# Seven of eight blocks of the first four w_out tiles, moved into the last attention step

## The edit

`begin_output(j)` computes blocks 0 to 6 of tile j of the first 256 output columns into PSUM bank j, and leaves the accumulation open. It is called for j = 0 ahead of the last step's transposes, for j = 1 between these transposes and the last values product, and for j = 2 and 3 behind it. The three fillers of this step and the eight behind it are gone. In the product stage the first four tiles add only the last block.

```diff
                 if t == 5:
                     pe.wait_ge(s_yg, heads_made(NU - 1, 0))
-                if t == 7:
+                stay_awake(nc, chip, 6, count)
+
+            def begin_output(j):
+                if j == 0:
                     pe.wait_ge(s_add, 2 * NT * NU)
-                stay_awake(nc, chip, 0 if t == 7 else 6, count)
+                    pe.wait_ge(s_back, 32 * (NU - 1))
+                    pe.wait_ge(ws.split, 1)
+                for i, k in enumerate(column_block(u) for u in range(NU - 1)):
+                    mm3(nc, chip.ps[:, j, 0:CH], m.yt.at(slice(None), k, slice(j * P, j * P + P)),
+                        ws.bufs[0].at(slice(None), k, slice(None)), i == 0, False)
...
+                    elif t < 7:
+                        keep_going(t, 3)
                     else:
-                        keep_going(t, 3)
+                        begin_output(0)
                     transposes(g)
...
                     elif t < 6:
                         keep_going(t, 2)
+                    elif t == 7:
+                        begin_output(1)
...
-            stay_awake(nc, chip, 0, 8)
+            begin_output(2)
+            begin_output(3)
...
-            def tile(out, n, b, j):
-                for k in range(KT):
+            def tile(out, n, b, j, blocks=range(KT)):
+                for k in blocks:
                     last = mm3(nc, out, yt.at(slice(None), k, slice(j * P, j * P + P)),
-                               ws.bufs[b].at(slice(None), k, slice(None)), k == 0, k == KT - 1)
+                               ws.bufs[b].at(slice(None), k, slice(None)), k == 0, k == blocks[-1])
...
-                tile(chip.ps[:, u % 4, 0:CH], n, n, j).then_inc(s_mm, 1)
+                blocks = (column_block(len(UNITS) - 1),) if u < 4 else range(KT)
+                tile(chip.ps[:, u % 4, 0:CH], n, n, j, blocks).then_inc(s_mm, 1)
```

## The program it belongs to

```python
yb = neighbourhood_attention(qb, kb, vb, na_rpb[i]) * jax.nn.silu(zb)
y = jnp.einsum('bse,ed->bsd', jnp.concatenate([ya, yb], axis=-1), w_out[i])
x = x + y
gate = jax.nn.sigmoid(jnp.einsum('bsd,de->bse', x, w_ple_gate[i]))
x = x + gate * jnp.einsum('bsp,pd->bsd', p[i], w_ple_proj[i])
```

## Baseline

| | before |
|---|---|
| median of three runs | 3211.34 us |
| profiled execution, own time | 3213.44 us |
| its span | 3211.6 us |
| mean granted clock of TensorE | 0.994 |
| TensorE matmul busy | 3131.0 us, 97% |
| VectorE busy | 2052.9 us, 64% |
| GpSimd busy | 1429.8 us, 45% |
| ScalarE busy | 1055.1 us, 33% |

### Profiler output for the unedited kernel

One profiled execution on the slowest core, in us unless ns is written; L12 is line 12 of the kernel. 1 busy time (PEld: TensorE's weight loads), 2 busy tenths in 40 slices (PEclk: granted clock), 3 DMA queues, 4 the chain that ended last, 5 costly groups with the idle time before them and its releaser, 6 DMA issues.

```text
span 3211.6 us, 52104 instructions
## 1 busy us (share of the span) xinstructions
PE 3131.0 (97%) x19410; PEld 2725.5 (85%) x19410; DVE 2052.9 (64%) x3796; ACT 1055.1 (33%) x2049; POOL 1429.8 (45%) x1207
## 2 busy tenths in 40 slices
PE   8999999989998999999999999999999999999998
PEld 8898989979997888888888888988889888888886
DVE  4757575755789312587777775555553777777766
ACT  3545454541123211332222221544341422222221
POOL 5434344415644233665555544411104755555543
PEclk9999999999999999999999999999999999999999
DMA  6211201043111211111111111000002011111111
GB/s 195 77 55 40 65 27 60 31 176 92 67 34 47 60 52 40 66 53 52 52 52 52 52 52 63 8 21 17 17 14 99 27 53 52 52 52 52 52 52 53
DMA packets 181832, 179.62 MB, mean 56 GB/s; under 512 B 50235, under 2 KB 163067, under 8 KB 181499
## 3 DMA queue, kind: packets, MB, share of 16 engines
q1 hardware_dynamic: 181566, 177.02, 17.3%
q10 hardware_dynamic: 96, 0.26, 0.0%
HBM read 160.12 MB, written 22.38 MB: 57 GB/s over the span
## 4 chain that ended last, share of the span: by engine, by line
PE 62%; DVE 2%; ACT 1%; issue 1%; POOL 1%; POOLq 0%; DVEq 0%; ACTq 0%
PE banks L2658 16%; PE banks L79 13%; PE banks L81 13%; PE banks L80 13%; PE banks L3475 2%; PE banks L3452 1%; PE banks L215 1%; PE banks L3409 0%; PE banks L3410 0%; POOL x L183 0%; PE banks L3391 0%; PE banks L3418 0%; POOL rstd L178 0%; ACT x L199 0%; DVE x L2895 0%
## 5 line engine op out<-in xcount | busy, mean ns | idle before, releaser
L2895 DVE TENSOR_TENSOR x<-x,banks 128x512 f32<-128x512 f32 x784 | 523.3, 687 | 241.6 <-PE banks L2658 233.1
L79 PE MATMUL banks<-winbuf_hi,xt_hi 128*128 128x256 f32 x1024 | 302.2, 295 | 11.8 <-ACT qkn L921 5.8
L81 PE MATMUL banks<-winbuf_hi,xt_lo 128*128 128x256 f32 x1024 | 290.1, 283 | 0.0
L80 PE MATMUL banks<-winbuf_lo,xt_hi 128*128 128x256 f32 x1024 | 290.0, 283 | 0.0
L79 PEld LDWEIGHTS banks<-winbuf_hi,xt_hi 128*128 128x128 f32 x1024 | 196.2, 192 | 33.4 <-issue 12.8
L79 PE MATMUL banks<-h1t_hi,f1w_buf_hi 128*128 128x512 f32 x512 | 199.6, 390 | 1.6 <-issue 1.6
L79 PE MATMUL banks<-h3t_hi,f2w_buf_hi 128*128 128x512 f32 x512 | 199.5, 390 | 1.6 <-issue 1.6
L81 PE MATMUL banks<-h1t_hi,f1w_buf_lo 128*128 128x512 f32 x512 | 199.2, 389 | 0.0
L81 PE MATMUL banks<-h3t_hi,f2w_buf_lo 128*128 128x512 f32 x512 | 199.2, 389 | 0.0
L80 PE MATMUL banks<-h3t_lo,f2w_buf_hi 128*128 128x512 f32 x512 | 199.2, 389 | 0.0
L80 PE MATMUL banks<-h1t_lo,f1w_buf_hi 128*128 128x512 f32 x512 | 199.2, 389 | 0.0
(11 more groups left out here) (545 smaller groups left out, 9408.1 us busy)
## 6 DMA issues: line engine op xcount, KB each, us to landing
f1w_raw<-in_w_ff SPq DMA_DIRECT2D x32, 1024.0 KB, 5.2
f2w_raw<-in_w_ff SPq DMA_DIRECT2D x32, 1024.0 KB, 5.1
winraw<-in_w_in SPq DMA_DIRECT2D x128, 128.0 KB, 3.3
gluw_raw<-in_ssm_w_glu SPq DMA_DIRECT2D x14, 512.0 KB, 4.2
x<-in_x SPq DMA_DIRECT2D x8, 512.0 KB, 6.3
wow_raw<-in_w_out SPq DMA_DIRECT2D x4, 1024.0 KB, 5.8
x<-in_x SPq DMA_DIRECT2D x1, 4096.0 KB, 13.8
gew_raw<-in_w_ple_gate SPq DMA_DIRECT2D x4, 1024.0 KB, 5.0
```

What stands on the lines that cost most here:

```text
L79: nc.tensor.matmul(out, a.hi, b.hi, start=start, stop=False)
L80: nc.tensor.matmul(out, a.hi, b.lo, start=False, stop=False)
L81: return nc.tensor.matmul(out, a.lo, b.hi, start=False, stop=stop)
L2895: nc.vector.tensor_tensor(xx, xx, chip.ps[:, 4 + 2 * (p % 2) + g, :], ALU.add).then_inc(s_acc, 1)
```

## Timing with the edit

About level: a run takes 0.18% more time than it did.

The changed kernel takes 3218.03 us at the median of 19 runs, against 3211.55 us for the kernel before beside it: a ratio of 1.0018, with a 95% interval from 1.0011 to 1.0024. That is 5.8 us slower by the ratio (3.5 to 7.7 by its interval). One of the 19 runs fell out of all order at 9637.87 us, and the ratio is formed without it; the other 18 lie between 3212.8 and 3220.7 us.

The account below looks back on a forecast made before the run. The prediction took TensorE to bound the kernel. It summed 4.1 us later behind the parameter loads and about 1.0 us of slower clock to 5.1 us slower, 3216.4 us, with a range of 3212.5 to 3219.5.

Parts of the forecast that it names:

- The stage starts later: Start of the product stage: about 5.1 us later, with TensorE ending the attention stage at 724.9 us instead of 718.45.
- The gain of 10.1 us in the product stage: TensorE at the parameter transposes behind tile 5: gain of 10.1 us, but a stall of some 9, going on 4.1 later.
- The slower clock behind the wait: TensorE's clock after the idle time at the parameter loads: a dip costing about 1.0 us, 1.3 at most.
- the next stages start from the same transposes: After the parameter transposes: VectorE's parameter chain and so the next stages start from them, so no give-back of the 4.1 us.
- The way to the other side: Parameter loads of the product stage: they land early enough, the product keeps its whole gain, 5 us faster, 3206.3 us.

## Looking back

### Why the prediction was right

The main cause: the change lets TensorE reach the wait for ten parameter loads about 9 us before they land, since it takes 10.1 us of matmuls out of the tiles ahead of that wait while the loads are issued only when the stage begins, and that is now 5.4 us later. TensorE stood still for 9.1 us. With these loads issued early the changed kernel took 3205.8 us instead of 3218.0, and the same early loads in the kernel before left it at 3210.9. With the loads where they were and only the wait moved behind two more tiles the changed kernel took 3210.5 us.

The forecast was 3216.4 us, slower by 5.1; measured were 3218.03 us and 5.8. Point by point:

- The stage starts later, since TensorE is now the last engine of the attention stage. Forecast 5.1 us; the traces show 5.4: the last step takes 13.1 us in the changed kernel and its three variants, which all have the partial tiles, against 7.7 in the two kernels without.
- The gain of 10.1 us in the product stage was forecast to be eaten by a wait of some 9 us. It was 9.1. The loads landed 16.5 us from the stage's start, 16.4 before: in all four kernels that issue them at the start of the stage TensorE or ScalarE was released 16.4 to 16.5 us from there, and that is why the slack of 1 us before turned into the wait. TensorE passed the transposes 5.4 - 1.0 = 4.4 us later than before, where 4.1 was forecast.
- The slower clock behind the wait was the term that was mis-sized: forecast about 1.0 us, 1.3 at most, from a stretch of 3 us at 0.55. That was one window inside a longer dip (in the same trace the clock was still granted 0.81 from 706 to 708 us), so it gave the least that such a dip costs and not the most. The clock stood at 0.50, 1.2 GHz where 2.4 is the full rate, from 738.0 to 743.5, and 27 matmuls took 0.21 us each instead of 0.12, which is 2.5 us. With 34 identity matmuls as fillers in the wait the clock stayed at 1.00 and the product stage was 2.5 us shorter. The Trainium skill, TensorE: Matmul & The Clock Gate, section "Part 1: The HAM clock gate", says that "the default state is throttled, and activity releases the throttle"; the trace agrees.
- The forecast also had it that the next stages start from the same transposes, so that nothing is given back. That was wrong by 1.5 us. The changed kernel was 1.7 us behind, measured from the stage's start, when the next stage's first weights (`w_ple_gate`) were loaded (58.6 against 56.9 us), and 0.2 us behind at the end of the stage. GpSimd, which ends the stage, won it back at one wait, for the `w_ple_proj` part of these weights. It waited 6.1 us for them before and 4.6 after (its rows stand below). The load took 6.7 us to land before and 5.2 after; in the kernel before with early parameter loads it took 6.6, in the other three with the partial tiles 5.3 to 5.6. From the end of that wait to the first load of the next stage it is 40.6 us in all six traces, within 0.1. Why the load lands sooner is open. The give-back that wasn't forecast took away 1.5 us and the slower clock cost 1.5 more than forecast. That these two cancel was luck, and it is why the sum was close: 5.4 - 1.0 + 2.5 - 1.5 = 5.4, near the 5.6 us by which the last attention step and the product stage together are longer in the traces, and the 5.8 of the ratio.

```profile
784.10 2.33 POOL L338 CAST gew_buf_hi<-gew_raw 128x2560 fp32r<-128x2560 f32 x1 [6.08 <-DMA gew_raw<-in_w_ple_proj]
```
```profile
785.39 2.33 POOL L338 CAST gew_buf_hi<-gew_raw 128x2560 fp32r<-128x2560 f32 x1 [4.60 <-DMA gew_raw<-in_w_ple_proj]
```

- The way to the other side, that the loads would come in time and the kernel take 3206.3 us, was what happened once they were issued early: 3205.8.

The spans of the two profiles differ by 6.5 us, which only adds up with three differences outside the two changed stretches: the profile before was 4.3 us behind ahead of the changed step, and the one after lost 3.3 us more in the gated-embedding stage, the one behind the product, and 1.9 behind that (5.6 - 4.3 + 3.3 + 1.9 = 6.5). That the 3.3 us belong to the change is open: the kernel with fillers in the wait has them too (from the stage's first load to the first of the next one 123.7 and 125.1 us in these two, against 120.2 to 120.7 in the other four), and the profiled run of the kernel with fillers was 6.6 us above its median, where the other five were 1.1 to 1.9 above theirs.

### What to carry to other kernels

When work is moved ahead of a stage change, ask what in the next stage starts at the change and not at the work: a load issued there keeps its distance from the start of the stage, and the engine that was relieved arrives at it early. Compare the relief (10.1 us here) with the slack at the first wait behind it (1.1 us here); what goes beyond the slack becomes a wait, unless the loads move ahead too or the wait moves behind more work. Here the first was worth 12 us, with new places in memory for the landing buffers, and the second 8 us by the ratios and 5 by the traces, with one number changed.

### What the runs showed of the hardware

The time that the clock takes to come back varies more than I had thought. Behind 9.1 us of idle time TensorE stayed at half rate for 5.9 us of work; behind 3.2 us, in the kernel with the wait two tiles later, for some 6.3 (740.3 to 746.6). In the profile of the kernel before, a wait of 3.5 us that ended at 680.7 us left it slow until about 690, while the same wait in the changed kernel, which ended at 679.1, left it slow only until 682.3. The windows of the kernel before and of the changed one, from 685 to 691 us:

```profile
685.00:691.00 6.00, 6.00 (x42) 5.24 (x40) 2.17 (x7) 2.14 (x5) 0.00 (x0) 0.61 0.68 227
```
```profile
685.00:691.00 6.00, 5.87 (x59) 5.05 (x60) 4.15 (x15) 3.36 (x9) 0.00 (x0) 1.00 0.91 344
```

The code is the same up to there. The profile before was 1.5 us behind at the end of that wait and 4.2 us behind when both were at full rate again, so 2.7 of the 4.3 us by which the two profiles differ ahead of the change come from the clock. It is one reason not to subtract spans.

VectorE's smallest operations can last as long as a GpSimd instruction. The timeline of the changed kernel in the gated-embedding stage:

```profile
863.65 5.70 POOL L340 TENSOR_TENSOR gew_buf_lo<-gew_raw,gew_buf_hi 128x2560 fp32r<-128x2560 f32 x1
863.87 5.82 DVE L1822 TENSOR_TENSOR rot_tmp<-rot,small 128x64 f32<-128x64 f32 x2
869.61 0.41 DVE L1920 TENSOR_TENSOR gate<-gate,banks 128x256 f32<-128x256 f32 x1
...
870.66 0.48 DVE L1822 TENSOR_TENSOR rot_tmp<-rot,small 128x64 f32<-128x64 f32 x2
```

Two operations of 128 x 64 take 0.48 us free, and 5.82 while GpSimd's subtraction runs; they end 0.34 us behind it. The operation that TensorE waits for, L1920, stands behind them, and this is the wait of 3.3 us. The Trainium skill, SBUF — State Buffer, section "SBUF: two separate sides", describes a port pair that a VectorE operation with two SBUF inputs and a GpSimd operation that reads SBUF take as an exclusive lock for the whole instruction; the trace agrees, though no run here isolated it. In the kernel before, the same collision is there (5.74 us, at 863.61), with TensorE waiting 0.8 us only; VectorE's next `gate` operation came at 870.05 there.
